# First mixer: the attention outputs leave their bank by ScalarE, with the inverse row sum as its scale

### Which function is being tuned?

```python
def _dense_attention(q, k, v, scale, score_eq, out_eq):      # MLA and grouped heads, value width 64
    def block_fn(qb):
        s = jnp.einsum(score_eq, qb, k).astype(jnp.float32) * scale
        p = jax.nn.softmax(s, axis=-1)
        return jnp.einsum(out_eq, p.astype(v.dtype), v)
    return _sweep_query_blocks(block_fn, q)

def diff_block(qb, k_b=k_b, v_b=v_b, lam=lam):               # differential heads, value width 128
    s = jnp.einsum("bhcqd,bhcsd->bhcqs", qb, k_b).astype(jnp.float32) * scale_b
    p = jax.nn.softmax(s, axis=-1)
    a = p[:, :, 0] - lam * p[:, :, 1]
    return jnp.einsum("bhqs,bhsv->bhqv", a.astype(v_b.dtype), v_b)

mix = jnp.concatenate([o_a, o_b, o_c], axis=-1)
x = x + mix @ w_o[l]
```

### Which lines change?

For the maps that are not subtracted (16 of 20 in a layer), VectorE only forms the inverse row sum and signals it (`inv_done`); ScalarE scales the output out of the bank, one instruction for each of the two token blocks, and signals `o_done`. In its program these stand after the exponentials of the step and before `units` and `aside`. Subtracted maps stay with VectorE. The second block's attention does not use the option.

```diff
-        def attention(E, maps, aside, act_copies=False, units=None, lag=1):
+        def attention(E, maps, aside, act_copies=False, units=None, lag=1, act_outputs=False):
...
                     if E.kind == "dve":
                         if "sink" in a:
                             E.link(e.tensor_tensor(psum_[:, sc2], psum_[:, sc2], esink[:, sc2], ALU.add))
-                        E.link(e.reciprocal(rsum[:, sc2], psum_[:, sc2]))
+                        if act_outputs:
+                            wait(e, o_done, g - 3)
+                        i = e.reciprocal(rsum[:, sc2], psum_[:, sc2])
+                        if act_outputs:
+                            i.then_inc(inv_done, 1)
+                            e.wait_ge(inv_done, E.inv.at(m + 1))
+                        else:
+                            E.link(i)
                         if a.get("minus"):
                             E.link(e.tensor_scalar(rsum[:, sc2], rsum[:, sc2], nlam[:, 0:1], None, ALU.mult))
+                    by_scalar = act_outputs and not a.get("minus")
+                    if E.kind == "act" and by_scalar:
+                        e.wait_ge(inv_done, E.inv.at(m + 1))
+                        e.wait_ge(o_full, g + 1)
+                        for tb in range(TB):
+                            i = nc.scalar.activation(a["out"][:, tb, :], ob[:, tb * w:(tb + 1) * w], ACT.Copy,
+                                                     scale=rsum[:, 2 * (m % 4) + tb:2 * (m % 4) + tb + 1])
+                        i.then_inc(o_done, 1)
+                    if E.kind == "dve" and not by_scalar:
                         e.wait_ge(o_full, g + 1)
...
-            attention(E, maps, fill, act_copies=True, units=units, lag=2)
+            attention(E, maps, fill, act_copies=True, units=units, lag=2, act_outputs=True)
```

More of the change, by code:

```diff
@@ L411, in build @@
         ye_hi = sem("ye_hi")
+        inv_done = sem("inv_done")
         sc_full = sem("sc_full")
@@ L452, in __init__ @@
                 self.b2 = 0
-                self.map = Count()
+                self.map, self.inv = Count(), Count()
                 self.ff = Count()
@@ L877, in attention @@
             E.map.n += M
+            if act_outputs:
+                E.inv.n += M
         def add_to_x(E, alpha, banks):
```

### Where does the old version spend its time?

The page is one execution under the profiler, slowest core; times in us unless marked ns, Lnnn a source line. Parts: engine busy times, 40 slices in busy tenths (PEclk is TensorE's granted clock), DMA queues, the critical chain, the costliest instruction groups (busy, mean ns, idle before and its releaser), DMA issues.

```text
span 2410.9 us, 31716 instructions
## 1 busy us (share of the span) xinstructions
PE 2296.3 (95%) x11904; PEld 1953.6 (81%) x11904; DVE 1704.5 (71%) x2344; ACT 1479.7 (61%) x2137; POOL 236.0 (10%) x142
## 2 busy tenths in 40 slices
PE   7889999879999999999999899999999999999997
PEld 7777888777888899788799778888888888888885
DVE  6755556773555636655644679999999999999998
ACT  5545445554444455444455368787877777787776
POOL 1430000332000250100233000000000000000000
PEclk9889999989999999999999899999999999999998
DMA  7314555412655533555543469999999999999996
GB/s 284 114 45 166 186 190 189 160 45 88 211 189 178 192 128 123 193 191 187 201 141 123 140 227 367 350 364 344 364 354 359 360 347 361 358 355 355 365 345 235
DMA packets 156990, 570.94 MB, mean 237 GB/s; under 512 B 18528, under 2 KB 18880, under 8 KB 156192
## 3 DMA queue, kind: packets, MB, share of 16 engines
q1 hardware_dynamic: 153744, 555.58, 65.3%
q0 software_dynamic: 3088, 13.27, 1.6%
HBM read 567.72 MB, written 1.05 MB: 236 GB/s over the span
## 4 chain that ended last, share of the span: by engine, by line
PE 87%; DVE 8%; ACT 3%; issue 1%; POOL 1%; DMA 0%; DVEq 0%; SPq 0%; POOLq 0%; ACTq 0%
PE bank L486 24%; PE bank L488 24%; PE bank L487 23%; PE bank L1846 3%; PE bank L1847 2%; PE bank L1848 2%; PE bank L848 2%; PE bank L1495 2%; DVE w_lo L428 1%; PE bank L2315 1%; PE bank L826 1%; PE bank L2336 1%; DVE X L1734 1%; PE bank L705 1%; ACT w_hi L422 1%
## 5 line engine op out<-in xcount | busy, mean ns | idle before, releaser
L428 DVE TENSOR_TENSOR w_lo<-raw,w_hi 128x1024 fp32r<-128x1024 f32 x986 | 1189.7, 1224 | 312.5 <-ACT w_hi L422 285.8
L422 ACT CAST w_hi<-raw 128x1024 fp32r<-128x1024 f32 x1055 | 1101.4, 1051 | 338.6 <-PE bank L488 283.2
L486 PE MATMUL bank<-w_hi,x_hi 128*128 128x512 f32 (+2 forms) x2592 | 1021.0, 394 | 20.0 <-DVE x_lo L1758 7.9
L488 PE MATMUL bank<-w_hi,x_lo 128*128 128x512 f32 (+2 forms) x2592 | 1003.6, 387 | 0.0
L487 PE MATMUL bank<-w_lo,x_hi 128*128 128x512 f32 (+2 forms) x2592 | 1002.2, 387 | 0.0
L486 PEld LDWEIGHTS bank<-w_hi,x_hi 128*128 128x128 f32 x2592 | 491.6, 190 | 113.9 <-POOL w_lo L428 8.5
L488 PEld LDWEIGHTS bank<-w_hi,x_lo 128*128 128x128 f32 x2592 | 490.7, 189 | 97.2
L487 PEld LDWEIGHTS bank<-w_lo,x_hi 128*128 128x128 f32 x2592 | 491.8, 190 | 89.8
L428 POOL TENSOR_TENSOR w_lo<-raw,w_hi 128x1024 fp32r<-128x1024 f32 x69 | 164.8, 2393 | 538.6 <-ACT w_hi L422 533.8
L1716 POOL TENSOR_TENSOR small<-small 128x1 f32<-128x1 f32 x10 | 9.2, 915 | 1171.2 <-ACT small L1712 1171.1
L1846 PE MATMUL bank<-x_hi,w_hi 128*128 128x256 f32 x384 | 110.7, 288 | 0.0
(11 more groups left out here) (234 smaller groups left out, 1850.6 us busy)
## 6 DMA issues: line engine op xcount, KB each, us to landing
raw<-in_stream SPq DMA_DIRECT2D x1055, 512.0 KB, 5.7
tab<-in_lngb POOLq DMA_DIRECT2D x5, 1024.0 KB, 7.5
arena<-in_rpb POOLq DMA_DIRECT2D x16, 256.0 KB, 6.8
tab<-in_rowv POOLq DMA_DIRECT2D x2, 640.0 KB, 10.0
X<-in_x SPq DMA_DIRECT2D x1, 1024.0 KB, 5.1
out_y<-X SPq DMA_DIRECT2D x2, 512.0 KB, 2.6
tab<-in_ropec POOLq DMA_DIRECT2D x2, 448.0 KB, 5.4
tab<-in_ropes POOLq DMA_DIRECT2D x2, 448.0 KB, 7.0
```

Of the source, the lines that this page charges most:

```text
L422: nc.scalar.copy(w_hi[:, s % SPLIT, :], raw[:, slot, :]).then_inc(hi_done, 1)
L428: e.tensor_tensor(w_lo[:, s % SPLIT, :], raw[:, s % RAW, :], w_hi[:, s % SPLIT, :].bitcast(F32), ALU.subtract).then_inc(done, 1)
L486: pe.matmul(out, xh, wh, start=first, stop=False)
L488: return pe.matmul(out, xl, wh, start=False, stop=last)
```

### What were the times without the change?

| | |
|---|---|
| time, median of 3 runs | 2413.52 us (2411.14 to 2419.07) |
| the profiled execution | 2412.68 us, span 2410.9 us, mean granted clock 0.975 |
| busy over the span | PE 95%, DVE 71%, ACT 61%, POOL 10% |
| chain that ended last, by engine | PE 87%, DVE 8%, ACT 3% |

### What happened to the run time?

Change in run time: +0.17%.

The changed kernel takes 2419.53 us, the median of 13 runs (2417.83 to 2420.90); the kernel before, beside it, took 2413.59 us (13 runs, 2411.14 to 2419.07). The ratio is 1.0017 with a 95% interval of 1.001 to 1.0024: slower by 0.1 to 0.24%. The runs of the kernel before fall in two groups some 5 us apart (in a later series 14 of 27 between 2411.6 and 2413.4 us, at a listed mean granted clock of 0.975 to 0.977, and 13 between 2417.0 and 2418.6 us, at 0.974 to 0.975), so its median depends on how many fall in each; its trace is of the shorter kind, 2412.68 us, and none was taken of the longer, so what lengthens those runs stays open.

The account below looks back on a forecast made before the run. Waits alternating through VectorE and ScalarE were taken to bound each first mixer, then TensorE in its last third. Per layer 2.0 + 0.7 = 2.7 us, 2.3 after absorption; 4.6 us over two layers gave 2418 us (2411 to 2426).

Parts of the forecast that it names:

- In the last third of the mixer the change is free, because TensorE sets the pace.: First mixer, 160 to 180 us: ScalarE waits 2.52 us for busy TensorE, so neither VectorE's nor ScalarE's change reaches the end.
- In the five steps with a head unit ScalarE's two instructions delay VectorE by 0.4 us each, 2.0 us a layer.: First mixer of each layer: added ScalarE instructions precede the heads' activation VectorE waits for; 5 x 0.4 = 2.0 us.
- The first two multiplications taken from VectorE shorten its run by 0.8 us.: First mixer, where VectorE runs without a break: only the first two removed multiplications shorten its run, 0.8 us.
- One value product waits for ScalarE's exponentials and starts 0.7 us later, in each layer.: First mixer: a TensorE value product waits 1.1 us of exponentials less 0.42 us saved, about 0.7 us, counting the 0.8.
- Some of the sum is absorbed, 2.7 to 2.3 us a layer.: First mixer of each layer: the sum of 2.7 us, less what is absorbed, leaves 2.3 us.
- The rival, that VectorE sets the pace and gains 0.42 us seven times a layer, 2408 us.: Most of steps 3 to 13: VectorE, unstopped by value products, gains 0.42 us seven times; 2408 us; no separate chance given.

### Why the time was forecast, and the steps that missed

The forecast was 2418 us (2411 to 2426), 4.6 us or 0.19% more than before; measured were 2419.53 us against 2413.59 us, a ratio of 1.0017 (1.001 to 1.0024). Time and direction held. That the ratio comes so near to 0.19% is partly luck: between the two traces the span grew by 6.2 us, so the terms added up to 1.6 us too little, and two of them were wrong.

The main cause is shown by the traces. A mixer has 20 attention maps, worked on in steps; a head unit is the transposing of a later head, which ScalarE takes out of its bank before VectorE. The lag is how much later an instruction starts in a kernel's trace than in that of the kernel before. The cause: in five steps of each layer's first mixer ScalarE has to take a finished attention output out of the bank before it may turn to the transposed head for which VectorE is waiting. At those steps the changed kernel falls behind by 4.9 us over both layers, of 6.5 us lost in the two mixers. With the same output instructions executed twice there, the five steps lost 9.3 us; the kernel took 2424.57 us, which also holds about 4 us from three falls of the granted clock behind the mixers that the changed kernel's trace lacks. With only these outputs moved, 10 of 32, the five steps lost 5.1 us and the kernel took 2417.35 us against 2413.35 us of the kernel before. With only the other 22 moved, the five steps lost nothing and the mixers 0.6 us; the kernel took 2416.30 us, with a ratio whose interval includes 1. With all of them placed behind the head activation the five steps lost 0.3 us over both layers.

Point by point:

- **In the last third of the mixer the change is free, because TensorE sets the pace.** Held. From the row maximum of map 15 to the mixer's end the lag grows by 0.1 us in either layer, with eight outputs in that stretch on ScalarE, which still waits 2.09 us for TensorE ahead of its copy.
- **In the five steps with a head unit ScalarE's two instructions delay VectorE by 0.4 us each, 2.0 us a layer.** The mechanism held; the term was too small. The two instructions hold ScalarE for 0.50 us at a width of 128 and 0.40 us at 64, and the steps lost 0.48 to 0.59 us (one of them, step 7 of the second layer, 0.20): 2.60 and 2.26 us. The time of VectorE's multiplication, which it no longer does, is not missing from the path: its wait grew, from 0.81 to 2.29 us in step 7.
- **The first two multiplications taken from VectorE shorten its run by 0.8 us.** This step failed; nothing of the 0.8 us was gained. VectorE's lag is -0.17 us ahead of the first and -0.18 us behind the instruction that follows it. That instruction, 64 elements, started 0.34 us earlier against its neighbours and took 2.21 us instead of 1.87: it ended, in both traces, within 0.1 us of a GpSimd subtraction (100.48 against 100.40 us in the changed kernel, 100.65 against 100.57 us before). This agrees with the Trainium skill, "SBUF — State Buffer", section "Who interferes with whom", by which a VectorE instruction with two inputs in SBUF contends with a GpSimd instruction that reads SBUF, as both do here. Where the second multiplication had been, VectorE now waits 0.68 us for TensorE's scores.
- **One value product waits for ScalarE's exponentials and starts 0.7 us later, in each layer.** The mechanism held; the size did not. The value product meant, that of map 3, started at 110.41 us instead of 109.36, 1.05 us later. (Its own wait fell from 1.63 to 0.67 us, as TensorE itself came to it 2.0 us later.) That of map 1, which the forecast left out, also started 1.05 us later and waited 1.96 us for ScalarE where it had waited 0.74 for VectorE. In the second layer steps 5 to 7 lost 1.2 us. In the first they gained 0.4 us, which is luck: the granted clock at that place, 0.86 from 110 to 120 us in the kernel before, was 1.00 in the changed kernel.
- **Some of the sum is absorbed, 2.7 to 2.3 us a layer.** This step failed: the mixers lost 2.8 us in the first layer and 3.7 us in the second, so more was lost on the way and nothing absorbed. The forecast left the clock out. Behind step 13 TensorE came back later (by 1.9 us in the first layer), stayed at 1.2 GHz for longer, and lost another 0.6 and 0.2 us there.
- **The rival, that VectorE sets the pace and gains 0.42 us seven times a layer, 2408 us.** It did not come. In the five steps VectorE waits for ScalarE's head activation, 2.29 us in step 7.

What stays open: moving the outputs behind the head activation did not bring the time back (2418.92 us), although the loss in the mixers fell from 6.5 to 1.9 us. In that variant's trace the granted clock fell at the entries of three feed-forward parts, which cost about 1.3 us each; at the first two the trace of the kernel before has full clock. TensorE's idle time ahead of the first is the same (1.38 and 1.49 us before, 1.38 and 1.50 us there, and 1.38 and 1.50 us in the changed kernel, whose clock did not fall), so the idle time does not explain it. The Trainium skill, "TensorE: Matmul & The Clock Gate", section "What's actually happening", says that the gate's observation runs free of the kernel's start. By that rule a mere shift of the program could be enough; the traces do not contradict it, and no run here shows it.

### What carries over to other kernels?

Before work is moved from a busy engine to an idle one, look in the idle engine's program at what stands behind the place where it is put: an instruction that another engine waits for, started without a wait of its own, was delayed here by the full time of what was put in front (0.50 us a pair), once per step. An engine with much idle time on average can still be the one that the next instruction waits for. And where a change is worth less than a percent, set instruction starts of the two traces against each other, stage by stage: the whole time of a variant can hide a mended stage behind the clock's falls elsewhere.

### What did the runs show of the hardware?

- A short VectorE instruction can be held until a GpSimd instruction ends: one of 12 elements, which took 0.17 us in another step (93.72 us in the kernel before), took 1.80 us, and 2.24 us where GpSimd started later, ending each time within 0.04 us of the GpSimd instruction. Time saved on VectorE ahead of such an instruction was lost in it: with a multiplication of 0.42 us gone, VectorE's lag moved by 0.01 us.
- ScalarE's output instructions of 64 and 128 elements take 0.32 and 0.37 us in the records, but hold the engine for only 0.20 and 0.25 us each when they follow one another (0.40 and 0.50 us a pair). The Trainium skill, "VectorE: DVE Perf Modes", section "The TRN2 errata — SBUF-src ops pay a fixed extra latency per instruction", gives ScalarE from PSUM 172 cycles and one per element at 1.2 GHz, by which I estimate 0.20 and 0.25 us; the trace agrees for the pace, not for the recorded duration.
- A fall of the granted clock costs by where it lands: the same step of the mixer took 4.83 us at full clock, and 6.42 to 6.46 us in two traces where the clock fell during it.
